# A Conformer trunk in fp32: norm products as one VectorE operation, and the down weights' sums moved into VectorE's order

### What does this kernel compute?

```python
D_MODEL, SEQ, D_FF = 1024, 1024, 2816          # 16 query heads, 4 key/value heads of 64
def rmsnorm(x, w):
    y = x * lax.rsqrt(jnp.mean(x * x, axis=-1, keepdims=True) + NORM_EPS)
    return y * w
def swiglu(h, w_gate, w_up, w_down):
    return (jax.nn.silu(h @ w_gate) * (h @ w_up)) @ w_down
# one layer, then the final norm; everything is float32
x = x + 0.5 * swiglu(rmsnorm(x, ffn1_norm), ffn1_w_gate, ffn1_w_up, ffn1_w_down)
x = x + sink_window_attention(rmsnorm(x, mix_norm), w_qkv, b_qkv, sinks, w_o, b_o)
x = x + 0.5 * swiglu(rmsnorm(x, ffn2_norm), ffn2_w_gate, ffn2_w_up, ffn2_w_down)
return rmsnorm(x, final_norm)
```

### Which lines change?

The norm's product becomes one operation on DVE, x times `rstd` times the weights (`normed`), at the place in DVE's order where `rstd` is ready; POOL's product and ACT's scaling go, and with them the semaphore `weighted`, whose waiters wait for `hn_done`. The single-tile `rstd` is written with one-input operations. In the first norm the variance of a tile is put ahead of the root of the tile before. The sums of the down weights go from POOL into DVE's order: T3 of a group ahead of the splits of a step in `DOWN_SUM_AT`, T2 behind them, T4 behind steps 24 to 34, T1 behind steps 36 to 46. POOL keeps the natural sums, the bias addition and the softmax scaling; its bias addition waits for the product. ACT loses all 31 scalings.

```diff
+DOWN_SUM_AT = [9, 10, 11, 12, 13, 14, 15, 16, 18, 19, 20]
...
-                    sp.wait_ge(weighted, norms_before)
+                    sp.wait_ge(hn_done, norms_before)
                 sp.dma_start(norm_w[:, :], row_of(vector)).then_inc(norm_w_loaded, 16)
...
             def first_forms(q):
-                for j in range(6):
-                    weigh_form(q, j)
-                natural_sums(q, 0)
-                weigh_form(q, 6)
-                natural_sums(q, 1)
-                weigh_form(q, 7)
-                natural_sums(q, 2)
-                natural_sums(q, 3)
-
-            def down_sums(q):
...
+                for j in range(4):
+                    natural_sums(q, j)
 
             first_forms(0)
-            down_sums(0)
-
-            for t in range(TT):
-                pool.wait_ge(down_free, 20 + t + 1)
-                if t >= 4:
-                    pool.wait_ge(turned, t - 3)
-                weigh_to(N_MIX + t, hn[:, t % 4, :])
+
             pool.wait_ge(b_o_loaded, 16)
             for t in range(TT):
 
-                pool.wait_ge(square_done, N_MIX + t + 1)
+                pool.wait_ge(hn_done, N_MIX + t + 1)
                 pool.tensor_tensor(x_res[:, t, :], x_res[:, t, :], b_o_row[:, :], ALU.add).then_inc(b_o_added, 1)
...
                 if tiles == 1:
-                    step(dve.scalar_tensor_tensor(out=stat[:, CORR, c], in0=stat[:, R0, c], scalar=stat[:, R0, c],
-                                                  in1=stat[:, VAR, c], op0=ALU.mult, op1=ALU.mult))
+                    step(dve.tensor_scalar(stat[:, CORR, c], stat[:, R0, c], stat[:, R0, c], stat[:, VAR, c],
+                                           ALU.mult, ALU.mult))
...
+                if tiles == 1:
+                    dve.tensor_scalar(stat[:, RSTD, c], stat[:, CORR, c], stat[:, R0, c], None, ALU.mult
+                                      ).then_inc(rstd_done, 1)
...
+            def normed(m, dst):
+
+                dve.wait_ge(norm_w_loaded, 16 * (m // TT + 1))
+                dve.wait_ge(rstd_done, m + 1)
+                dve.scalar_tensor_tensor(out=dst, in0=x_res[:, tile_of(m), :], scalar=stat[:, RSTD, m % 4:m % 4 + 1],
+                                         in1=norm_w[:, :], op0=ALU.mult, op1=ALU.mult).then_inc(hn_done, 1)
...
+            def down_sum(q, kind, g):
+
+                before = 4 * GROUPS * q
+                if kind == "T3":
+                    dve.wait_ge(down_w_loaded[B12][g // 4], 16 * (q + 1))
+                    dve.wait_ge(down_w_loaded[B22][g // 4], 16 * (q + 1))
+                    to, src, op = B12, (B22, B12), ALU.subtract
+                elif kind == "T2":
+                    dve.wait_ge(down_w_summed, before + 2 * g + 1)
+                    dve.wait_ge(down_ready, 2 * STEPS * q + 2 * (g + 1))
+                    to, src, op = B11, (B12, B11), ALU.add
...
+                dve.tensor_tensor(down_w[to][:, g, :], down_w[src[0]][:, g, :], down_w[src[1]][:, g, :], op
+                                  ).then_inc(down_w_summed, 1)
...
                 for n in range(SPLITS, 72):
                     if n % GROUPS == SPLITS and n > SPLITS:
                         for j in range(4):
                             add_down(q, n // GROUPS - 1, j)
+                    if n in DOWN_SUM_AT:
+                        down_sum(q, "T3", DOWN_SUM_AT.index(n))
                     down_lo_of(q, n)
+                    if n in DOWN_SUM_AT:
+                        down_sum(q, "T2", DOWN_SUM_AT.index(n))
+                    if 0 <= n - 24 < GROUPS:
+                        down_sum(q, "T4", n - 24)
+                    if 0 <= n - 36 < GROUPS:
+                        down_sum(q, "T1", n - 36)
...
+            variance(0)
             for j in range(4):
-                variance(j)
+                if j < 3:
+                    variance(j + 1)
                 rstd(j)
+                normed_form(0, j)
...
                 down_lo_of(0, 72 + t)
                 variance(N_MIX + t)
                 rstd(N_MIX + t)
+                normed(N_MIX + t, hn[:, t, :])
...
                 add_down(0, 6, t - 4)
                 variance(N_MIX + t)
                 rstd(N_MIX + t)
+                dve.wait_ge(turned, t - 3)
+                normed(N_MIX + t, hn[:, t % 4, :])
                 if t < 6:
                     norm_back(t - 2)
...
             rstd(N_FFN2, 4)
+            for j in range(4):
+                normed_form(1, j)
...
                 rstd(N_FINAL + n)
-
+                if n < TT - 1:
+                    if n >= 4:
+                        dve.wait_ge(stored[n % 4], 16)
+                    normed(N_FINAL + n, hn[:, n % 4, :])
             finish(TT - 1)
```

More of the change, by code:

```diff
@@ L469, in _ @@
                                base=0, pattern=[[-1, P]], channel_multiplier=1).then_inc(ident_ready, 1)
-            def weigh_to(m, dst):
-                pool.wait_ge(norm_w_loaded, 16 * (m // TT + 1))
-                pool.tensor_tensor(dst, x_res[:, tile_of(m), :], norm_w[:, :], ALU.mult).then_inc(weighted, 1)
-            def weigh_form(q, j):
-                m = N_FFN[q] + j
-                pool.wait_ge(square_done, m + 1)
-                if q and j < 4:
-                    pool.wait_ge(spilled[tile_of(m)], 16)
-                weigh_to(m, h_of(q, m))
             def natural_sums(q, j):
@@ L1227, in _ @@
             hi_wo(13)
-            for t in range(4):
-                scale_in(N_FFN2 + t, h_of(1, N_FFN2 + t))
             for v in range(4):
@@ L1286, in rstd, with normed_form @@
                 step(dve.tensor_scalar(stat[:, CORR, c], stat[:, CORR, c], -0.5, 1.5, ALU.mult, ALU.add))
-                dve.tensor_tensor(stat[:, RSTD, c], stat[:, R0, c], stat[:, CORR, c], ALU.mult).then_inc(rstd_done, tiles)
+                if tiles == 1:
+                    dve.tensor_scalar(stat[:, RSTD, c], stat[:, CORR, c], stat[:, R0, c], None, ALU.mult
+                                      ).then_inc(rstd_done, 1)
+                else:
+                    dve.tensor_tensor(stat[:, RSTD, c], stat[:, R0, c], stat[:, CORR, c], ALU.mult
+                                      ).then_inc(rstd_done, tiles)
+            def normed(m, dst):
[3 more added lines that the diff above has]
+                                         in1=norm_w[:, :], op0=ALU.mult, op1=ALU.mult).then_inc(hn_done, 1)
+            def normed_form(q, j):
+                m = N_FFN[q] + j
+                if q and j < 4:
+                    dve.wait_ge(spilled[tile_of(m)], 16)
+                normed(m, h_of(q, m))
             def finish(n):
```

61 lines of the change are left out of this document (11 added, 50 removed).

### What did one profiled run look like?

One profiled execution on the slowest core, in us unless ns is written; L12 is line 12 of the kernel. 1 busy time (PEld: TensorE's weight loads), 2 busy tenths in 40 slices (PEclk: granted clock), 3 DMA queues, 4 the chain that ended last, 5 costly groups with the idle time before them and its releaser, 6 DMA issues.

```text
span 1724.0 us, 22342 instructions
## 1 busy us (share of the span) xinstructions
PE 1625.4 (94%) x7480; PEld 1336.9 (78%) x7480; DVE 1114.5 (65%) x1752; ACT 725.2 (42%) x1463; POOL 311.3 (18%) x202
## 2 busy tenths in 40 slices
PE   4799999999998999799999996999999999989996
PEld 3578888888886888688888875788888888867884
DVE  5765666555469756563779978555666555597555
ACT  5433333333243444632666645333333333333445
POOL 5400000000029302330222136000000000193103
PEclk8799999999999999899999998999999999999997
DMA  4222233332394333253212421422223332853333
GB/s 162 68 92 92 97 106 107 120 117 91 129 333 148 106 97 97 65 112 86 62 49 51 137 84 37 146 92 91 97 91 121 101 130 95 306 184 122 97 95 121
DMA packets 155171, 195.55 MB, mean 113 GB/s; under 512 B 43104, under 2 KB 96480, under 8 KB 155104
## 3 DMA queue, kind: packets, MB, share of 16 engines
q1 hardware_dynamic: 155104, 194.68, 35.2%
HBM read 145.89 MB, written 48.76 MB: 113 GB/s over the span
## 4 chain that ended last, share of the span: by engine, by line
PE 74%; DVE 18%; ACT 3%; DMA 3%; issue 2%; POOL 0%; DVEq 0%; SPq 0%; ACTq 0%
PE bank L573 71%; DVE b_ring L1391 4%; DVE a_ring L1388 3%; DVE x_res L1627 1%; DVE slot L1347 1%; DMA a_raw<-hidden_forms 1%; DVE w L1268 1%; DVE forms L1305 1%; DMA stage_u<-in_ffn_w_up 1%; DVE stat L1281 1%; DVE stat L1287 1%; PE bank L773 1%; DVE x_res L1403 1%; DVE hT L1616 1%; DVE soft L1579 1%
## 5 line engine op out<-in xcount | busy, mean ns | idle before, releaser
L573 PE MATMUL bank<-forms,slot 128*128 128x512 f32 x3696 | 849.6, 392 | 9.6 <-DVE slot L1347 5.8
L573 PEld LDWEIGHTS bank<-forms,slot 128*128 128x128 f32 x3696 | 699.9, 190 | 157.5 <-DVE slot L1347 7.0
L573 PE MATMUL bank<-b_ring,a_ring 128*128 128x512 f32 x1848 | 437.6, 396 | 24.6 <-DVE b_ring L1391 24.5
L573 PEld LDWEIGHTS bank<-b_ring,a_ring 128*128 128x128 f32 x1848 | 349.2, 191 | 110.9 <-DVE b_ring L1391 39.1
L915 ACT ACTIVATE buf<-bank 128x512 f32<-128x512 f32 x132 | 78.7, 598 | 376.7 <-PE bank L573 376.7
L1388 DVE TENSOR_TENSOR a_ring<-a_raw,a_ring 128x512 fp32r<-128x512 f32 x154 | 142.6, 926 | 125.0 <-ACT a_ring L938 125.0
L1356 DVE TENSOR_TENSOR buf<-buf,bank 128x512 f32<-128x512 f32 x132 | 90.1, 685 | 204.7 <-PE bank L573 112.4
L938 ACT ACTIVATE a_ring<-a_raw 128x512 fp32r<-128x512 f32 x154 | 97.0, 630 | 235.5 <-DMA a_raw<-hidden_forms 235.5
L515 POOL TENSOR_TENSOR down_w<-down_w,down_w 128x512 f32<-128x512 f32 x22 | 37.4, 1698 | 873.1 <-DMA down_w<-in_ffn_w_down 873.1
L1391 DVE TENSOR_TENSOR b_ring<-down_w,b_ring 128x512 fp32r<-128x512 f32 x154 | 144.5, 938 | 0.0
L573 PE MATMUL bank<-w,hT 128*128 128x512 f32 (+1 forms) x576 | 119.7, 363 | 6.4 <-DVE x_res L1627 4.0
(11 more groups left out here) (104 smaller groups left out, 1439.4 us busy)
## 6 DMA issues: line engine op xcount, KB each, us to landing
hidden_forms<-buf SPq DMA_DIRECT2D x154, 256.0 KB, 2.1
a_raw<-hidden_forms SPq DMA_DIRECT2D x154, 256.0 KB, 2.7
stage_g<-in_ffn_w_gate SPq DMA_DIRECT2D x22, 1024.0 KB, 5.5
stage_u<-in_ffn_w_up SPq DMA_DIRECT2D x22, 1024.0 KB, 8.0
down_w<-in_ffn_w_down SPq DMA_DIRECT2D x16, 1024.0 KB, 8.4
x_res<-in_x SPq DMA_DIRECT2D x16, 512.0 KB, 7.8
stage_o<-in_attn_w_o SPq DMA_DIRECT2D x32, 256.0 KB, 4.0
stage_qkv<-in_attn_w_qkv SPq DMA_DIRECT2D x32, 256.0 KB, 3.7
```

The lines of the kernel that those rows point to most:

```text
L573: mm = pe.matmul(psum, lhs, rhs, start=(first and n == 0 and v == 0), stop=(last and n == len(parts) - 1 and v == 2), skip_group_check=True)
```

### What were the times without the change?

| what | value |
|---|---|
| median of the runs | 1729.6 us (1728.15 to 1730.12, 3 runs) |
| the profiled execution | 1725.97 us, its span 1724.0 us |
| granted TensorE clock, mean | 0.973 of full |
| PE busy | 1625.4 us, 94% of the span |
| DVE busy | 1114.5 us, 65% |
| ACT busy | 725.2 us, 42% |
| POOL busy | 311.3 us, 18% |

### Did it help?

Run time went down by 1.8%.

The changed kernel takes 1698.0 us (median; 1696.7 to 1698.7) against 1729.6: ratio 0.982, 95% interval 0.980 to 0.984. That is 31.6 us less by the medians, and 27.3 us less between the two profiled executions (1698.69 against 1725.97; spans 1696.9 and 1724.0). The forecast was 33.4 us off the profiled execution, or 1696.2 us by the medians, with a range of 1688 to 1711.

What follows compares the result with a forecast made beforehand. PE, busy 94%, bounds the kernel; only its gaps, where POOL works beside DVE, can be won. Terms 17.4 + 6.7 + 6.8 + 0 + 1.0 + 1.5 = 33.4 us off 1729.6 give 1696.2 us, range 1688 to 1711.

Steps and rivals of the forecast that it cites:

- Down sums, 17.4: Both down projections: with sums on DVE, splits are free of POOL and PE's gaps close, 8.7 us each, 17.4 in all.
- Rival 2: Down projections: DVE becomes the bound because slow splits belong to the stretch, not POOL; about 1826 us; chance 0.03.
- break-even: Down projections: DVE operation price at which 11 steps lose what else is won, 1.16 us each.
- The rule against it: Down steps: by the skill's 691 ns, four operations take 2.76 us against PE's 2.74; sum some 2 us smaller.
- Start, 6.7: First norm: products on DVE bring the third pair's splits from 58.70 to near 52 us, 6.7 us won; bounds 3 and 9.
- 2.1 us for a tile: Start: DVE's cost for each of four tiles (variance 0.35, inverse root 0.55, product 1.25), the last ready at 17.5 us.
- Mixer, 6.8: Mixer norm: PE resumes 7.0 us earlier, 1.8 given back to a slow stretch, 1.6 won later; bounds 3 and 9.
- 1.6 us from the late root: Mixer norm: the held inverse root and ACT's last scaling leave the last transpose's chain; of PE's 1.80 us wait, 1.6 won.
- Second norm and start, 1.0: Second norm wins nothing, product replacing the hold; in the second start the third pair's splits come about 1.0 us earlier.
- End, 1.5: End: PE's last matmuls start 1.8 us earlier, the seventh tile's product costs 0.3; 1.5 us won, 0 to 2.5.
- 1.8 us by which the last splits come earlier: End: with tiles at 3.6 us, the last b split comes at 1698.4 instead of 1700.2 us.
- Rival 1: Down stretch gives its 17.4 us, the norm stages nothing net as DVE's one queue is as late; 1712.2 us, chance 0.15.

Runs made afterwards that it cites:

- two halves: Kernel before with only the down sums on DVE: 1708.1 us, ratio 0.989; with only the norm products and new root forms: 1715.3 us, 0.993.
- idle work on POOL: Changed kernel plus unused POOL operations: steps 47 to 62 with two inputs 1697.4 us, one input 1697.3 us; steps 22 to 62 with two inputs 1730.3 us.
- six operations a step: Changed kernel plus two unused two-input DVE operations in each of the eleven steps holding the first two kinds of sums: 1710.2 us, ratio 0.990.
- bias_later: Changed kernel with POOL's eight output-bias additions waiting for the mixer's last norm product instead of each for its own tile's: 1695.3 us, ratio 0.981.
- splits_first: Changed kernel with the last five down splits drawn together on DVE and ACT, in the mixer and at the end: 1696.3 us, ratio 0.982.
- old_rstd: Changed kernel with the single-tile root's correction back in its old forms with two tensor inputs: 1703.5 us, ratio 0.986.
- products_alone: Kernel before with norm products on DVE and the new root forms, the down sums left on POOL: 1715.3 us, ratio 0.993.
- second_norm: Changed kernel with the second norm's first four products between additions, and the last tile's additions ahead of the sixth tile's correction and product: 1691.4 us, ratio 0.979.
- all orders: Changed kernel with second-norm, splits-together and bias-later reorderings plus further reorderings of additions, forward splits and the end's first root: 1669.7 us, ratio 0.967 to the kernel before.

### Why was the prediction right, and where it was off?

- *The sum.* It was 6 us too large (33.4, by stages 27.1), and the time came out within 2 us because the step to the median erred the other way: the profiled execution of before lies 3.6 us under its median, that of after 0.7 over. That was luck: the runs' spread, not the argument, closed the gap. Whether the change is worth 27 or 31.6 us is not shown more closely; its two halves, measured alone, give 28.7.
- *Down sums, 17.4.* Right in mechanism and, at 18.9, in size; a fed step is 2.72 us, not 2.74, and each projection had lost a little more. The two halves and the idle work on POOL show it: POOL's two-input operations, not the stretch, made the splits slow. Rival 2 (DVE the bound) fell with splits of 0.68 us. Its break-even can be seen: with six operations a step, 3.61 us, the projections lose 4.8 and 6.5 us. The first sums did wait for their weights, longer than the few tenths reckoned (1.97 us, 2.8 in all), but inside the lead.
- *The rule against it.* The Trainium skill, "VectorE: DVE Perf Modes", section "The TRN2 errata", puts 691 ns on this operation: the 88 sums last 684 on average, which agrees. The estimate of 2.76 us for four, which let the next start only when the pipe is empty, is not borne out (the Trainium skill itself adds, in "VectorE: DVE Perf Modes", section "The DRAIN you can't avoid", that a next operation which is not held starts earlier): 0.60 us from start to start, four in 2.41 us (501.66 to 504.07), and 71 steps without a gap.
- *Start, 6.7 against 5.5.* The step that failed is the 2.1 us for a tile and what follows the fourth: a tile takes 2.26 us (10.28 to 12.54), so the splits begin at 18.02 instead of 17.5, and from there to the first gate/up product it takes 6.2 us, not 5.4, for all forward splits stand behind the fourth product and PE waits 2.90 us for them at 18.75. The product comes at 24.18 (forecast 22.9), and the loop as much later; after it the products of tiles 5 to 7 met POOL's sums (up to 2.41 us), as said.
- *Mixer, 6.8 against 4.5.* The tile pitch was nearly right (3.84 us, forecast 3.7). The first row block was 7.9 us earlier in the stage, not 8.5, and PE resumed 6.0 us earlier in the stage, not 7.0 (its wait 4.34 us, forecast 3.7), and 24 products behind it took 5.49 us instead of 3.13: 2.36 given back, not 1.8. The step that failed is the 1.6 us from the late root: only the wait of 0.68 us ahead of the tile before went. The product that "may meet" the bias addition did meet it, 3.06 us, and PE's last wait stayed at 1.70 us against 1.80; bias_later shows that this is what held it. It is one of the signs of being wrong that the prediction named, a product of 2 us or more in the mixer norm.
- *Second norm and start, 1.0 against -2.2.* The norm alone was nearly as said (additions at the same place, PE's wait 4.35 us against 4.03); 1.1 us more went with a longer stretch at the low clock (12 products in 5.46 us against 4.58). That varies between executions: splits_first, old_rstd and products_alone took 4.57 or 4.58 us at the same place, bias_later 5.46. In the start the step that failed is "about 1.0 us earlier": the third pair's splits, 1.4 us late already by the first gate/up product, came another 0.8 us late (84.9 us behind the stage's first product, 82.7 before). I had not seen that the sixth tile's product stands ahead of the additions which free PE's banks (a wait of 2.00 us against 1.26 before). second_norm moves both and wins 7 us. At the third pair the last tile's product, held to 2.40 us beside POOL's sums, stands ahead of the splits in the same way; that place was not tested by itself.
- *End, 1.5 against 0.3.* The step that failed is the 1.8 us by which the last splits come earlier: four tiles and a fifth pair of splits took 18.85 us (1654.11 to 1672.96) against 19.33 before (1680.92 to 1700.25), 0.5 less. The later tiles come every 3.84 us, not 3.6, and the first takes 6.05, for ACT's order was missing from the sum: the first root needs a table load (1.28 us) and stands behind a split whose row lands late, so DVE idles 2.48 us. The slow first tile, which I had counted for the old kernel alone, is there in the new one too.
- *Rival 1* (the norm stages give nothing net) was wrong by about 8 to 11 us, though all four of its places came out below the forecast, mostly by its reason: one engine's queue.

### What carries over to other kernels?

When work moves from a second engine into the one that feeds TensorE, count two things apart: the price of the operation once it is alone (from its own rows), and what it now stands in front of. The first was right here to a tenth of a microsecond (product 1.28 us, forecast 1.25; sum 0.60); the second was worth some 28 us by reordering alone (1698.0 to 1669.7), nearly as much as the change. An engine's lead over TensorE, in microseconds, is what decides whether a slower operation costs time: while it lasted, 1.45 us in place of 0.60 cost nothing, and once it was used up, 15.9 of the 16.8 us reckoned came out.

### What did the runs show of the hardware?

Behind the mixer's wait of 4.34 us TensorE ran at a granted clock of 0.50 of full, behind one of 1.45 us at the full one. The changed kernel's busy time by stretch behind its wait of 4.34 us, and the same place in the kernel with all orders, behind 1.45 us (PEclk is the third value from the end):

```profile
706.40:708.40 2.00, 1.99 (x9) 1.99 (x10) 0.00 (x0) 0.00 (x0) 1.60 (x1) 0.50 1.00 256
708.40:710.40 2.00, 2.00 (x11) 2.00 (x11) 0.00 (x0) 0.00 (x0) 2.00 (x2) 0.50 1.06 211
```
```profile
696.30:698.30 2.00, 1.96 (x16) 1.96 (x17) 1.48 (x6) 1.24 (x3) 0.00 (x0) 1.00 0.74 238
```

0.50 is 1.2 of 2.4 GHz. The gap's price was thus 4.34 us and 2.36 us more; between executions of like code the second part varies from 1.3 (bias_later, 4.39 us for the same 24 products behind a wait of 4.06) to 2.4 us. In these runs it does not grow with the wait: behind the 6.08 us of splits_first the 24 products took 4.43 us. And POOL's operation with one tensor input, 128x512 in fp32, is longer than the one with two: 1.63 us on average against 1.28 in the two kernels with idle work (spans on POOL are rough, but two of the former take 3.1 to 3.9 us), both beside DVE's splits.
